# Pooling by small tables on TensorE, and a reordered layer tail, in a four-layer trunk

## The chip, the cores and the metric

One core of a Trainium2 chip runs the whole kernel in one launch. The metric is the device time of that launch in microseconds; the time before is the median of three runs.

## The reference, cut to what matters

384 tokens (128 of a prompt, 256 latent) of width 1024 go through four layers. Layers 0 and 3 mix by attention, layer 1 by pooling, layer 2 by retention; a mixture of experts follows each.

```python
for i in range(DEPTH):                       # 4
    hp = _modulate(_rmsnorm(xp, norm1[i]), mp[0], mp[1])
    hs = _modulate(_rmsnorm(xs, norm1[i]), ms[0], ms[1])
    ...                                      # the mixer of layer i, gated and added
    hp = _modulate(_rmsnorm(xp, norm2[i]), mp[3], mp[4])
    ...
    xp = xp + mp[5] * _moe(hp, *moe_args)
    xs = xs + ms[5] * _moe(hs, *moe_args)

def _pool_mixer(h, w, scale):
    ...
    for gi, win in enumerate(POOL_WINDOWS):  # 2, 4, 8, 16
        lo, hi = gi * POOL_GROUP, (gi + 1) * POOL_GROUP
        start = jnp.clip(t - win // 2, 0, L)
        end = jnp.clip(t + win - win // 2, 0, L)
        mean = (csg[end] - csg[start]) / (end - start)
        outs.append((mean - hf[..., lo:hi]) @ w[gi])
    return jnp.concatenate(outs, axis=-1) * scale
```

## The kernel before

The tokens are three tiles of 128 rows; tile 0 is the prompt. In the experts' stage TensorE works through nine rows of expert work; GpSimd then fetches two expert outputs for each tile from DRAM, VectorE adds them to x (a "take"), adds what TensorE scatters for the overflow units ("units"), and the next layer's norm begins: ScalarE squares, GpSimd takes the inverse root, VectorE and ScalarE scale half a row each, TensorE transposes, and both evacuate into hT with the modulation. In the tail VectorE does the takes of tiles 0 and 1, then the units of both, before the first mean square. In the pooling layer VectorE makes window sums by doubling, divides by the counts and subtracts, group by group, from the padded transposed tokens. TensorE meanwhile multiplies the last five panels of the modulation weights, makes two sets of gate rows, and then projects the pooled tokens in two halves. In layers 2 and 3 TensorE projects tile 0 and only then transposes tiles 1 and 2.

Of the kernel before, what the change touches and what calls it, by code (L numbers as in the profile page):

```python
# [44 lines left out]
PAD = 8  # L45
PW = PAD + SEQ + PAD + PAD + DEC + PAD
POFF = (PAD, 3 * PAD + SEQ, 3 * PAD + SEQ + 128)
WINDOWS = (2, 4, 8, 16)


def shape_constants():
# [31 lines left out]
    cnt = np.ones((4, PW), np.float32)  # L83
    for g, win in enumerate(WINDOWS):
        for off, n in ((POFF[0], SEQ), (POFF[1], DEC)):
            s = np.arange(n)
            cnt[g, off:off + n] = np.clip(s + win - win // 2, 0, n) - np.clip(s - win // 2, 0, n)
    return {"k_base": base, "k_ret": ret, "k_rope": rope, "k_cnt": (np.float32(1) / cnt)}
# [17 lines left out]
def build_trunk(nc, A, O, depth=DEPTH):  # L106
# [71 lines left out]
    def x_scaled(n, t):  # L178
# [15 lines left out]

    (hp, win_a, win_b, icnt), _ = region(("h_padded", [KD, PW]), ("win_a", [2, PW]), ("win_b", [2, PW]),
                                         ("inv_count", [4, PW]), start=mix0)
    (uT,), dn_end = region(("pool_u", [KD, PW]), start=dn2_at)
    assert dn_end <= dn2_at + 2 * size([2, D])
# [35 lines left out]
    ytok = [tmp_row, ybuf[:, 1, :], hgt[:], hg_rows[:, 1, :], tmp_row, hg_rows[:, 0, :]]  # L234
# [183 lines left out]
    def _(sp):  # L418
# [55 lines left out]
        for l in range(depth):  # L474
            f = first_panel["mix", l]
            n = first_panel["end", l] - f
            if l:
                sp.wait_ge(sem("row_gateup"), ROWS * l)
                sp.wait_ge(sem("quads_done"), l)
                if l % 3 == 2:  # L480
                    for s in (f, f + 1):
                        sp.wait_ge(*released(s - 2))
                        load_panel(sp, s, ret_qkv_source(0) if s == f else ret_gate_source(0))
                else:
                    for s in range(f, f + min(n, 2)):
                        load_next(s)
# [19 lines left out]
            else:  # L506
# [5 lines left out]
                elif l == 1:  # L512
                    for idx in range(WOVEN, STATIC_ADA):
                        load_late(idx)
                    last_late = {LATE[(idx - 2) % 3]: idx + 1 for idx in range(STATIC_ADA - 3, STATIC_ADA)}
# [299 lines left out]

    def pe_pool(pe, l):
        f = first_panel["mix", l]
        pe_turn(pe, 2 * l, 1)
        pe_turn(pe, 2 * l, 2)
        for t in range(TILES):  # L820
            pe_hT(pe, 2 * l, t)
        pe.wait_ge(sem("mods_ready"), l + 3)
        for idx in range(WOVEN, STATIC_ADA):
            pe_static_product(pe, idx)
            if idx == WOVEN + 1:
                pe_gate_bc(pe, 2 * l, 2, (0, 1, 2, 3))
            elif idx == STATIC_ADA - 2:
                for i in range(4):
                    pe.wait_ge(sem("gate_bc"), 8 * l + i + 1)
                    pe_broadcast(i, 5, i // 2, i % 2).then_inc(sem("gate_ps"), 1)  # L830
        panel_landed(pe, f)
        for half in range(2):
            if half == 1:
                pe_static_columns(pe, 5)
            if half == 0:
                pe.wait_ge(sem("gate_bc"), 8 * (l + 1))
            pe.wait_ge(sem("pool_u"), 2 * half + 2)
            for t in range(TILES):
                for g in range(2):
                    for c in range(2):  # L840
                        q = 2 * (2 * half + g) + c
                        last = PE.matmul(ps[3 * half + t][:, g * 256:(g + 1) * 256],
                                         uT[:, q, POFF[t]:POFF[t] + 128], panel[f % 2][:, q, 0:256],
                                         start=c == 0, stop=c == 1)
                last.then_inc(sem("proj_done"), 1)
        pe_turn(pe, 2 * l + 1, 0)
# [115 lines left out]
    def pe_route(pe, l):  # L962
# [35 lines left out]
        tokens(2)  # L998
        if l:
            pe_keep_busy(pe, 2)  # L1000
# [177 lines left out]
    def _(pe):  # L1178
# [12 lines left out]
        for l in range(depth):  # L1191
            if l:
                if l > 1:
                    pe_keep_busy(pe, 6)
                pe_turn(pe, 2 * l, 0)
                if l > 1:
                    pe_keep_busy(pe, 2)
# [21 lines left out]
    def hT_out(l, sub, k, t):  # L1219
        if l % 3 == 1 and sub == 0:  # L1220
            return hp[:, k, POFF[t]:POFF[t] + 128]
# [3 lines left out]
    def _(dve):  # L1225
# [65 lines left out]
        def evacuate(l, sub, t):  # L1291
# [3 lines left out]
            for k in range(4):  # L1295
                last = V.tensor_scalar(hT_out(l, sub, k, t), ps[2 * t][:, k * 128:(k + 1) * 128], mod_col(1 + 3 * sub, k, c),
                                       mod_col(3 * sub, k, c), ALU.mult, ALU.add)
            last.then_inc(sem("hT_dve"), 1)

        def residual(l):  # L1300
# [28 lines left out]
            if l % 3 == 1:  # L1329
                root(n, 0)  # L1330
                root(n, 1)
                evacuate(l, 1, 0)
            else:
# [86 lines left out]

        def pool(l):
            dve.wait_ge(sem("cleared"), 2)
            dve.wait_ge(sem("hT_dve"), 3 * (2 * l + 1))
            dve.wait_ge(sem("hT_act"), 3 * (2 * l + 1))
            dve.wait_ge(sem("table_landed"), 16)
            for g, win in enumerate(WINDOWS):
                src = hp[:, 2 * g:2 * g + 2, :]
                bufs, m, lo, hi = (win_a, win_b), 1, 0, PW

                while m < win:  # L1430
                    a, b = (1, 0) if m == 1 else (m // 2, m // 2)
                    lo, hi = lo + a, hi - b
                    dst = bufs[0][:]
                    step(V.tensor_tensor(dst[:, :, lo:hi], src[:, :, lo - a:hi - a], src[:, :, lo + b:hi + b], ALU.add))
                    src, bufs, m = dst, bufs[::-1], 2 * m
                dst = bufs[0][:]
                step(V.tensor_tensor(dst[:, :, PAD:PW - PAD], src[:, :, PAD:PW - PAD],
                                     icnt[:, g:g + 1, PAD:PW - PAD].broadcast_to([128, 2, PW - 2 * PAD]), ALU.mult))
                V.tensor_tensor(uT[:, 2 * g:2 * g + 2, PAD:PW - PAD], dst[:, :, PAD:PW - PAD],
                                hp[:, 2 * g:2 * g + 2, PAD:PW - PAD], ALU.subtract).then_inc(sem("pool_u"), 1)  # L1440
                dve.wait_ge(sem("pool_u"), g + 1)
# [374 lines left out]
        def last_row(l):  # L1816
# [14 lines left out]
            take(l, 2)  # L1831
            take(l, 3)

        def take(l, i):

            t, a = divmod(i, 2)
            dve.wait_ge(sem(f"y_gathered{i}"), 16 * (l + 1))
            V.scalar_tensor_tensor(x[:, t, :], ytok[i], rt[:, 403 + 3 * a + t:404 + 3 * a + t], x[:, t, :],
                                   ALU.mult, ALU.add).then_inc(sem("y_used"), 1)
            dve.wait_ge(sem("y_used"), 2 * TILES * l + i + 1)  # L1840
# [31 lines left out]
        def units_in(l, t, half):  # L1872

            dve.wait_ge(sem("unit_sum"), 2 * (TILES * l + t) + half + 1)
# [12 lines left out]

        def tail(l):

            n = 2 * l + 2  # L1890
            for t in range(2):
                units_in(l, t, 0)
                units_in(l, t, 1)
            mean_square(n, 0)
            if l + 1 == depth:
                take(l, 4)
                mean_square(n, 1)
                final(0)
# [6 lines left out]
            elif (l + 1) % 3 == 1:  # L1905
                take(l, 4)
                mean_square(n, 1)
                scale_low(n, 0)
                take(l, 5)
                scale_low(n, 1)  # L1910
                units_in(l, 2, 0)
                units_in(l, 2, 1)
                evacuate(l + 1, 0, 0)
                mean_square(n, 2)
                evacuate(l + 1, 0, 1)
                scale_low(n, 2)
                evacuate(l + 1, 0, 2)
            else:
                scale_low(n, 0)
                evacuate(l + 1, 0, 0)  # L1920
                take(l, 4)
                take(l, 5)
                units_in(l, 2, 0)
                units_in(l, 2, 1)
                mean_square(n, 1)
                scale_low(n, 1)
                mean_square(n, 2)
                scale_low(n, 2)
                evacuate(l + 1, 0, 1)
# [10 lines left out]
        for l in range(depth):  # L1940
# [9 lines left out]
            elif l % 3 == 1:  # L1950
                pool(l)
            else:
                retention(l)
            if l == 1:
                collect(5)
# [37 lines left out]
            more_quads(dve, more, passes, l)  # L1993
# [4 lines left out]
    def _(act_e):  # L1998
# [33 lines left out]
        def evacuate(l, sub, t, lo=4, hi=KD):  # L2032

            n, c = 2 * l + sub, COND[t]
            if lo == 4:
                e.wait_ge(sem("mods_ready"), l + 3 if n else 2)
                e.wait_ge(sem("hT_ps"), 2 * (TILES * n + t) + 2)
            for k in range(lo, hi):
                last = S.activation(hT_out(l, sub, k, t), ps[2 * t + 1][:, (k - 4) * 128:(k - 3) * 128], ACT.Identity,  # L2039
# [4 lines left out]
        def norm(l, sub):  # L2044
            n = 2 * l + sub
            if sub == 0:
                order = "e0 e1 e2" if n == 0 else "s0 t0 s1 x0 x1 e0 s2 x2 e1 e2" if l % 3 == 1 else "s0 x0 e0 s1 x1 s2 x2 e1 e2"
            elif l % 3 == 1:
                order = "a0 a1 a2 s0 s1 s2 x0 x1 e0 x2 e1 p0 e2 p1 p2"
            else:  # L2050
                order = "a0 s0 x0 c4 a1 s1 e0 x1 a2 s2 f1 x2 g1 p0 e2 p1 p2"
            for what, t in order.split():
# [13 lines left out]
                elif what == "t":  # L2066
                    e.dma_start(icnt[:], A["k_cnt"].rearrange("(o g) w -> o g w", o=1).broadcast_to([128, 4, PW]))\
                        .then_inc(sem("table_landed"), 16)
                elif what == "a":
                    square_low(n, t)  # L2070
                elif what == "c":
                    if l == 0:
# [4 lines left out]
        def gate(n, banks):  # L2077
            into = (gate_bc, moe_gate)[n % 2]
            for c in range(2):
                for half in range(2):  # L2080
                    e.wait_ge(sem("gate_ps"), 4 * n + 2 * c + half + 1)
                    S.activation(into[:, c, half * 512:half * 512 + 512], ps[banks[2 * c + half]][:], ACT.Copy)\
                        .then_inc(sem("gate_bc"), 1)
# [10 lines left out]
        def attention(l):  # L2094
# [20 lines left out]
            for h in range(NQK):  # L2115
                b = ps[4 + h % 3] if h < HEADS else ps[h % 2]
                if h == HEADS and l == 0:
                    gate(0, (0, 1, 2, 3))
                    gate(1, (0, 1, 2, 3))
# [176 lines left out]
        for l in range(depth):  # L2296
# [6 lines left out]
            elif l % 3 == 1:  # L2303
                gate(2 * l, (0, 1, 2, 3))
                gate(2 * l + 1, (0, 1, 2, 3))
                stack_copy(5)
            else:
                retention(l)
            norm(l, 1)
# [109 lines left out]
```

## Time and profile before

| | before |
|---|---|
| time, median of three runs | 1513.16 us (1509.03 to 1514.37) |
| the profiled execution | 1513.5 us, span 1511.7 us |
| TensorE busy | 1421.4 us (94%) |
| VectorE busy | 773.6 us (51%) |
| ScalarE busy | 326.8 us (22%) |
| granted TensorE clock, mean | 0.983 |

TensorE is busy nearly throughout, so a change shows in the time where TensorE stands idle or runs slowly: at the tails of the layers and in the pooling layer. A timeline row gives the start, the duration, the engine, the line, the operation, the output and inputs with the shape and the count, and in brackets the idle time before it with what ended it.

### The profile page before, as it was taken

What the parts mean: (1) busy time and instruction counts of PE and PEld (TensorE: products, weight loads), DVE (VectorE), ACT (ScalarE), POOL (GpSimd) and SP (SyncE); (2) the same over time, 40 slices, a digit from 0 to 9 for tenths busy, and PEclk for the clock granted to TensorE, in tenths of its full rate; (3) what the DMA queues carried; (4) which work ended last, traced back from release to release, by engine and by line L of the source; (5) the groups of instructions that cost most, each with busy time, mean ns of one, the idle gap of its engine ahead of it and who ended that gap; (6) DMA issues with size and microseconds to landing.
All of it is one profiled execution on the core that took longest, in us unless ns stands there. A gap on an engine that the chain in (4) does not pass through costs nothing. (4 is left out here: it accounts for less than half of the span.)

```text
span 1511.7 us, 18113 instructions
## 1 busy us (share of the span) xinstructions
PE 1421.4 (94%) x6557; PEld 734.8 (49%) x6557; DVE 773.6 (51%) x1909; ACT 326.8 (22%) x731; POOL 88.3 (6%) x97
## 2 busy tenths in 40 slices
PE   6998998999779999899999999999999998999996
PEld 3334535444345443466666666445443445554442
DVE  1245204654667544676666666216554475146546
ACT  1105304111333101421111111013111305241111
POOL 0000011000210001000000000000001010110002
PEclk9999999999999999999999999999999998999998
DMA  9979957899896998845555555247998921038995
GB/s 380 406 303 372 421 230 320 350 424 421 340 380 270 423 422 344 290 140 180 177 171 173 170 174 204 100 179 302 423 423 347 390 108 63 9 158 337 423 423 222
DMA packets 124341, 430.56 MB, mean 285 GB/s; under 512 B 7424, under 2 KB 63584, under 8 KB 86752
## 3 DMA queue, kind: packets, MB, share of 16 engines
q1 hardware_dynamic: 108880, 390.64, 66.3%
q10 hardware_dynamic: 11920, 26.24, 4.5%
q0 software_dynamic: 3456, 12.58, 2.4%
q8 instruction: 49, 0.80, 0.2%
q14 instruction: 36, 0.29, 0.1%
HBM read 407.90 MB, written 21.53 MB: 284 GB/s over the span
## 5 line engine op out<-in xcount | busy, mean ns | idle before, releaser
L1031 PE MATMUL bank<-gate_up_weights,hT_gathered 128*64 128x512 f32 (+1 forms) x1280 | 253.7, 593 | 0.0
L864 PE MATMUL bank<-panel,hT 128*128 128x512 f32 x384 | 168.0, 597 | 3.3 <-DMA panel<-in_ret_w_in 2.4
L1031 PEld LDWEIGHTS bank<-gate_up_weights,hT_gathered 128*64 128x64 f32 (+1 forms) x1280 | 81.1, 132 | 164.6 <-issue 164.6
L1045 PE MATMUL bank<-down_weights,actT 128*64 128x512 f32 (+1 forms) x640 | 138.5, 603 | 2.5 <-ACT actT L2258 2.5
L1485 DVE SCALAR_TENSOR_TENSOR ada_sums<-panel,cond_columns,ada_sums 128x384 f32<-128x384 f32 x224 | 121.2, 610 | 0.0
L864 PEld LDWEIGHTS bank<-panel,hT 128*128 128x128 f32 x384 | 73.4, 192 | 92.8 <-issue 88.5
L675 PE MATMUL bank<-panel,hT 128*128 128x512 f32 x240 | 105.1, 595 | 1.8 <-ACT hT L2039 1.8
L675 PE MATMUL bank<-panel,oT 128*128 128x512 f32 x192 | 84.3, 595 | 1.3 <-ACT oT L2162 1.3
L1016 PE MATMUL bank<-h_hi,P 128*128 128x512 f32 x192 | 81.6, 425 | 0.0
L2245 ACT ACTIVATE silu<-bank 128x256 f32<-128x256 f32 x36 | 13.9, 385 | 290.1 <-PE bank L1031 290.1
L1317 DVE TENSOR_TENSOR residual_term<-bank,mixer_gate 128x512 f32<-128x512 f32 x24 | 16.4, 691 | 116.5 <-PE bank L675 71.0
L1016 PE MATMUL bank<-h_lo,P 128*128 128x512 f32 x192 | 75.6, 394 | 0.0
L675 PEld LDWEIGHTS bank<-panel,hT 128*128 128x128 f32 x240 | 44.9, 190 | 60.9 <-issue 58.6
L1045 PEld LDWEIGHTS bank<-down_weights,actT 128*64 128x64 f32 (+1 forms) x640 | 34.8, 130 | 64.2 <-issue 55.6
L1785 DVE COPY h_gathered<-bank 128x512 f32<-128x512 f32 x36 | 24.9, 692 | 78.2 <-PE bank L1016 74.9
L1812 DVE TENSOR_TENSOR y_rows<-bank,gate_of_slot 128x512 f32<-128x512 f32 x64 | 44.3, 692 | 40.0 <-PE bank L1045 37.9
L661 PE MATMUL bank<-panel,cond_columns 128*32 128x512 f32 x432 | 54.2, 623 | 10.7 <-DMA panel<-in_ada_panels 7.6
L675 PEld LDWEIGHTS bank<-panel,oT 128*128 128x128 f32 x192 | 35.8, 190 | 47.1 <-issue 47.1
L1803 DVE TENSOR_TENSOR act<-bank,silu 128x256 f32<-128x256 f32 x32 | 13.6, 425 | 87.2 <-ACT silu L2245 87.2
L873 PE MATMUL bank<-panel,hT 128*128 128x256 f32 x256 | 57.3, 382 | 0.0
L873 PEld LDWEIGHTS bank<-panel,hT 128*128 128x128 f32 x256 | 48.0, 190 | 8.3 <-issue 2.1
L1016 PEld LDWEIGHTS bank<-h_hi,P 128*128 128x128 f32 x192 | 36.0, 188 | 31.5 <-issue 26.0
(351 smaller groups left out, 1964.6 us busy)
## 6 DMA issues: line engine op xcount, KB each, us to landing
gate_up_weights<-in_gate_up_halves SPq DMA_DIRECT2D x144, 1024.0 KB, 13.8
down_weights<-in_down_rows SPq DMA_DIRECT2D x72, 1024.0 KB, 13.7
panel<-in_ada_panels SPq DMA_DIRECT2D x54, 1024.0 KB
panel<-in_w_ada SPq DMA_DIRECT2D x16, 1536.0 KB
ada_panel_third<-in_ada_panels SPq DMA_DIRECT2D x18, 1024.0 KB
y_by_slot<-y_rows ACTq DMA_DIRECT2D x32, 512.0 KB, 8.2
panel<-in_ret_w_in SPq DMA_DIRECT2D x16, 1024.0 KB
panel<-in_attn_w_qkv SPq DMA_DIRECT2D x5, 2048.0 KB
```

The source lines that it names most:

```text
L661: last = PE.matmul(ps[7][32 * g:32 * g + 32, :], cond[:, 2 * g + kk, at:at + 32], src[:, 2 * g + kk, :], start=idx == lo and kk == 0, stop ...
L675: last = PE.matmul(ps[bank][:], lhs(k, t), panel[s % 2][:, k, :], start=k == 0, stop=k == nk - 1)
L864: last = PE.matmul(ps[t][:], hT[:, k, t * 128:(t + 1) * 128], panel[f % 2][:, k, :], start=k == 0, stop=k == KD - 1)
L873: last = PE.matmul(ps[3][:, t * 256:t * 256 + 256], hT[:, k, t * 128:(t + 1) * 128], panel[(f + 1) % 2][:, k, 0:256], start=k == 0, stop=k ...
L1016: last = PE.matmul(ps[half][:], Pm[:, j, t, :], part[:, t, half * 512:half * 512 + 512], start=t == 0 and n == 0, stop=t == TILES - 1 and ...
L1031: last = PE.matmul(ps[2][width * s:width * s + width, :], hg[:, j, k, width * s:width * s + width], gu_ring[w][:, 2 * k // KD, :, k % (KD ...
L1045: last = PE.matmul(ps[6 + half][width * s:width * s + width, :], actT[:, c, width * s:width * s + width], dn_ring[w][:, c, half * 512:half ...
L1317: V.tensor_tensor(tmp[:, m % 2, :], ps[3 * half + t][:], gate_bc[:, COND[t], half * 512:half * 512 + 512], ALU.mult).then_inc(sem("mix_ter ...
L1485: last = V.scalar_tensor_tensor(out, src, cond[:, k, 30 + o:31 + o], out, ALU.mult, ALU.add)
L1785: V.tensor_copy(hgt[:, 512:1024], ps[1][:]).then_inc(sem("row_hgt_dve"), 1)
L1812: V.tensor_tensor(ybuf[:, q % 2, o], ps[6 + half][:], grow[:, o], ALU.mult).then_inc(sem("row_y"), 1)
L2245: S.activation(silu[:], ps[2][:, 0:FE], ACT.Silu).then_inc(sem("row_silu"), 1)
```

## The change

Pooling turns into a matmul. A constant table holds, for each of the four windows, the matrix "mean less identity", 128 rows by two pieces of 136 columns; it is loaded in layer 0. TensorE multiplies the scaled tokens by it, in place of transposing them, so that the banks hold pooled, transposed tokens, and VectorE and ScalarE only scale them on evacuation. The window sums on VectorE, the padded buffers and the memsets go away. The first two modulation panels are multiplied around the turn of tile 2, and the first half of the projection comes before the last three panels. The panel of pooling weights is loaded after two modulation panels instead of before them. VectorE collects the last stack of modulation sums later, within the residual.

In every layer's tail, units and mean square of tile 0 come ahead of the takes of tile 1, the scaled copy of tile 0 comes between those takes, and the buffers that the fetches land in change places; the last fetch waits for the third take. In layers 2 and 3 the evacuation of tile 1 comes ahead of the mean square of tile 2.

```diff
-    ytok = [tmp_row, ybuf[:, 1, :], hgt[:], hg_rows[:, 1, :], tmp_row, hg_rows[:, 0, :]]
+    ytok = [hgt[:], hg_rows[:, 1, :], tmp_row, ybuf[:, 1, :], hg_rows[:, 0, :], tmp_row]
...
     def pe_pool(pe, l):
-        pe_turn(pe, 2 * l, 1)
-        pe_turn(pe, 2 * l, 2)
-        for t in range(TILES):
-            pe_hT(pe, 2 * l, t)
+        pe_pool_turn(pe, l, 0)
+        pe_pool_turn(pe, l, 1)
+        pe_static_product(pe, WOVEN)
         pe.wait_ge(sem("mods_ready"), l + 3)
-        for idx in range(WOVEN, STATIC_ADA):
-            pe_static_product(pe, idx)
...
+        for i, bank in enumerate((0, 1, 4)):
+            pe_broadcast(bank, 2, i // 2, i % 2).then_inc(sem("gate_ps"), 1)
+        pe_pool_turn(pe, l, 2)
+        pe.wait_ge(sem("gate_bc"), 8 * l + 1)
+        pe_broadcast(0, 2, 1, 1).then_inc(sem("gate_ps"), 1)
+        pe_static_product(pe, WOVEN + 1)
         panel_landed(pe, f)
         for half in range(2):
-            if half == 1:
-                pe_static_columns(pe, 5)
             if half == 0:
+                pe.wait_ge(sem("gate_bc"), 8 * l + 4)
+                pe.wait_ge(sem("hT_dve"), TILES * (n + 1))
+            else:
+                pe.wait_ge(sem("hT_act"), TILES * (n + 1))
+                for i in range(4):
+                    pe_broadcast((6, 3, 4, 5)[i], 5, i // 2, i % 2).then_inc(sem("gate_ps"), 1)
+                for idx in range(WOVEN + 2, STATIC_ADA):
+                    pe_static_product(pe, idx)
                 pe.wait_ge(sem("gate_bc"), 8 * (l + 1))
-            pe.wait_ge(sem("pool_u"), 2 * half + 2)
...
+        pe_static_columns(pe, 5)
...
+        def first_tile(l):
+            units_in(l, 0, 0)
+            units_in(l, 0, 1)
+            mean_square(2 * l + 2, 0)
...
+            with dve.Else():
+                first_tile(l)
+                take(l, 2)
+                first_low(l)
+                take(l, 3)
...
         def tail(l):
             n = 2 * l + 2
-            for t in range(2):
-                units_in(l, t, 0)
-                units_in(l, t, 1)
-            mean_square(n, 0)
+            units_in(l, 1, 0)
+            units_in(l, 1, 1)
             if l + 1 == depth:
+                final(0)
+                mean_square(n, 1)
                 take(l, 4)
-                mean_square(n, 1)
-                final(0)
                 take(l, 5)
...
             else:
-                scale_low(n, 0)
                 evacuate(l + 1, 0, 0)
                 take(l, 4)
-                take(l, 5)
-                units_in(l, 2, 0)
-                units_in(l, 2, 1)
                 mean_square(n, 1)
                 scale_low(n, 1)
+                take(l, 5)
+                units_in(l, 2, 0)
+                units_in(l, 2, 1)
+                evacuate(l + 1, 0, 1)
                 mean_square(n, 2)
                 scale_low(n, 2)
-                evacuate(l + 1, 0, 1)
                 evacuate(l + 1, 0, 2)
```

## Rows read from the trace of the kernel before

**Rows 1.** Timeline of TensorE in the pooling layer.

```profile
417.03 6.09 PE L661 MATMUL bank<-panel,cond_columns 128*32 128x512 f32 x32 [2.07 <-ACT h_padded L2039]
...
434.66 1.92 PE L661 MATMUL bank<-panel,cond_columns 128*32 128x512 f32 x16 [1.16 <-DMA panel<-in_ada_panels]
...
442.61 5.43 PE L842 MATMUL bank<-panel,pool_u 128*128 128x256 f32 x24
```

**Rows 2.** Timeline at the first projections of layer 2 and layer 3.

```profile
616.74 8.73 PE L864 MATMUL bank<-panel,hT 128*128 128x512 f32 x16 [2.44 <-DMA panel<-in_ret_w_in]
...
628.09 13.97 PE L864 MATMUL bank<-panel,hT 128*128 128x512 f32 x32 [0.87 <-ACT hT L2039]
...
1190.93 2.64 DVE L1296 TENSOR_SCALAR hT<-bank,mods 128x128 f32<-128x128 f32 x8 [0.70 <-PE bank L596]
...
1193.08 29.42 PE L675 MATMUL bank<-panel,hT 128*128 128x512 f32 x68 [0.88 <-ACT hT L2039]
```

**Rows 3.** Timeline of VectorE at the end, the last addition of the units.

```profile
1503.90 1.29 DVE L1845 TENSOR_TENSOR x<-x,bank 128x512 f32<-128x512 f32 x2
```

More of the change, by code:

```diff
@@ L44 @@
 WIDE_P = 6 * D // WIDE
-PAD = 8
-PW = PAD + SEQ + PAD + PAD + DEC + PAD
-POFF = (PAD, 3 * PAD + SEQ, 3 * PAD + SEQ + 128)
 WINDOWS = (2, 4, 8, 16)
+REACH = max(WINDOWS) // 2
+SPAN = 128 + REACH
 def shape_constants():
@@ L82, in shape_constants, with less_mean @@
     rope = np.ascontiguousarray(rope.transpose(1, 0, 2))
[L83 to L88, printed above, removed]
+    def less_mean(n, win):
+        s = np.arange(n)
+        lo, hi = np.clip(s - win // 2, 0, n), np.clip(s + win - win // 2, 0, n)
+        inside = (s[:, None] >= lo[None, :]) & (s[:, None] < hi[None, :])
+        return inside * (np.float32(1) / (hi - lo).astype(np.float32)) - np.eye(n, dtype=np.float32)
+    pool = [np.concatenate([less_mean(DEC, w)[0:128, 0:SPAN], less_mean(DEC, w)[128:, DEC - SPAN:]], axis=1) for w in WINDOWS]
+    return {"k_base": base, "k_ret": ret, "k_rope": rope,
+            "k_pool": np.ascontiguousarray(np.stack(pool, axis=1)).astype(np.float32)}
 def expert_layouts(inputs):
@@ L483, in _ @@
                         load_panel(sp, s, ret_qkv_source(0) if s == f else ret_gate_source(0))
-                else:
+                elif l % 3 == 0:
                     for s in range(f, f + min(n, 2)):
@@ L514, in _ @@
                         load_late(idx)
+                        if idx == WOVEN + 1:
+                            load_next(f)
                     last_late = {LATE[(idx - 2) % 3]: idx + 1 for idx in range(STATIC_ADA - 3, STATIC_ADA)}
@@ L814, in pe_attention @@
             pe_static_columns(pe, 4)
-    def pe_pool(pe, l):
-        f = first_panel["mix", l]
-        pe_turn(pe, 2 * l, 1)
-        pe_turn(pe, 2 * l, 2)
-        for t in range(TILES):
-            pe_hT(pe, 2 * l, t)
-        pe.wait_ge(sem("mods_ready"), l + 3)
-        for idx in range(WOVEN, STATIC_ADA):
-            pe_static_product(pe, idx)
[L825 to L830, printed above, removed]
+    POOL_BANKS = (2, 3, 6, 5)
@@ new lines, in pe_pool_turn @@
+    def pe_pool_turn(pe, l, t):
+        n = 2 * l
+        xs = x_scaled(n, t)
+        if t == 1:
+            pe.wait_ge(sem("moe_added"), TILES * l)
+        for half, scaled in enumerate(("xs_dve", "xs_act")):
+            pe.wait_ge(sem(scaled), TILES * n + t + 1)
+            for k in range(4 * half, 4 * half + 4):
+                lhs, g = xs[:, k * 128:(k + 1) * 128], k // 2
+                if t == 0:
+                    for lo, at in ((0, 0), (64, SPAN + REACH + 64)):
+                        last = PE.matmul(ps[half][:, k % 4 * 128 + lo:k % 4 * 128 + lo + 64], lhs, pool_m[:, g, at:at + 64],
+                                         start=True, stop=True)
+                    if k % 4 == 3:
+                        last.then_inc(sem("hT_ps"), 1)
+                elif t == 1:
+                    PE.matmul(ps[POOL_BANKS[g]][:, k % 2 * DEC:k % 2 * DEC + SPAN], lhs, pool_m[:, g, 0:SPAN],
+                              start=k % 2 == 0, stop=False)
+                else:
+                    for lo, hi in ((0, 2 * REACH), (2 * REACH, SPAN)):
+                        last = PE.matmul(ps[POOL_BANKS[g]][:, k % 2 * DEC + DEC - SPAN + lo:k % 2 * DEC + DEC - SPAN + hi], lhs,
+                                         pool_m[:, g, SPAN + lo:SPAN + hi], start=False, stop=k % 2 == 1 and hi == SPAN)
+                    if k % 2 == 1:
+                        last.then_inc(sem("hT_ps"), 1)
@@ new lines, in pe_pool @@
+    def pe_pool(pe, l):
+        f, n = first_panel["mix", l], 2 * l
+        pe.wait_ge(sem("table_landed"), 16)
+        pe_pool_turn(pe, l, 0)
+        pe_pool_turn(pe, l, 1)
+        pe_static_product(pe, WOVEN)
+        pe.wait_ge(sem("mods_ready"), l + 3)
+        pe.wait_ge(sem("hT_dve"), TILES * n + 1)
+        pe.wait_ge(sem("hT_act"), TILES * n + 1)
+        for i, bank in enumerate((0, 1, 4)):
[4 more added lines that the diff above has]
+        pe_static_product(pe, WOVEN + 1)
@@ L842, in pe_pool @@
                         last = PE.matmul(ps[3 * half + t][:, g * 256:(g + 1) * 256],
-                                         uT[:, q, POFF[t]:POFF[t] + 128], panel[f % 2][:, q, 0:256],
+                                         hT[:, q, t * 128:(t + 1) * 128], panel[f % 2][:, q, 0:256],
                                          start=c == 0, stop=c == 1)
                 last.then_inc(sem("proj_done"), 1)
+        pe_static_columns(pe, 5)
         pe_turn(pe, 2 * l + 1, 0)
@@ L998, in pe_route @@
         tokens(2)
+        if l == 1:
+            atleast(pe, "ada_mod", len(STACKS))
         if l:
@@ L1194, in _ @@
                     pe_keep_busy(pe, 6)
-                pe_turn(pe, 2 * l, 0)
+                if l % 3 != 1:
+                    pe_turn(pe, 2 * l, 0)
                 if l > 1:
@@ L1217, in mod_col, with hT_out @@
         return mods[:, v * KD + k, c:c + 1]
-    def hT_out(l, sub, k, t):
-        if l % 3 == 1 and sub == 0:
-            return hp[:, k, POFF[t]:POFF[t] + 128]
+    def hT_out(k, t):
         return hT[:, k, t * 128:(t + 1) * 128]
@@ L1295, in evacuate, with pool_prompt, pool_latent @@
             for k in range(4):
-                last = V.tensor_scalar(hT_out(l, sub, k, t), ps[2 * t][:, k * 128:(k + 1) * 128], mod_col(1 + 3 * sub, k, c),
+                last = V.tensor_scalar(hT_out(k, t), ps[2 * t][:, k * 128:(k + 1) * 128], mod_col(1 + 3 * sub, k, c),
                                        mod_col(3 * sub, k, c), ALU.mult, ALU.add)
             last.then_inc(sem("hT_dve"), 1)
+        def pool_prompt(l):
+            n = 2 * l
+            dve.wait_ge(sem("hT_ps"), 2 * TILES * n + 1)
+            for k in range(4):
+                last = V.tensor_scalar(hT_out(k, 0), ps[0][:, k * 128:(k + 1) * 128], mod_col(1, k, 0), None, ALU.mult)
+            last.then_inc(sem("hT_dve"), 1)
+        def pool_latent(l):
+            n = 2 * l
+            for g in range(2):
+                dve.wait_ge(sem("hT_ps"), 2 * TILES * n + 3 + g)
+                for k in range(2 * g, 2 * g + 2):
+                    last = V.tensor_scalar(hT[:, k, SEQ:T], ps[POOL_BANKS[g]][:, k % 2 * DEC:k % 2 * DEC + DEC], mod_col(1, k, 1), None,
+                                           ALU.mult)
+                last.then_inc(sem("hT_dve"), 1)
         def residual(l):
@@ L1332, in residual @@
                 evacuate(l, 1, 0)
+                collect(5)
             else:
@@ L1419, in attention @@
                     maxima(h + 2)
[L1421 to L1441, printed above, removed]
         def decay_tables():
@@ L1872, in units_in @@
         def units_in(l, t, half):
+            dve.wait_ge(sem("y_used"), 2 * (TILES * l + t) + 2)
             dve.wait_ge(sem("unit_sum"), 2 * (TILES * l + t) + half + 1)
@@ L1886, in final, with first_low, unit_passes @@
             last.then_inc(sem("final_ready"), 1)
+        def first_tile(l):
+            units_in(l, 0, 0)
+            units_in(l, 0, 1)
+            mean_square(2 * l + 2, 0)
+        def first_low(l):
+            if l + 1 < depth:
+                scale_low(2 * l + 2, 0)
+        def unit_passes(l):
+            r = passes[l]
+            done = sum(passes[:l]) if l else 0
+            with dve.If(r > 0):
+                take(l, 2)
+                take(l, 3)
+                dve.wait_ge(sem("y_used"), 2 * TILES * l + 4)
+                with dve.Fori(0, r) as p:
+                    more(done + p, p)
+                first_tile(l)
+                first_low(l)
+            with dve.Else():
+                first_tile(l)
+                take(l, 2)
+                first_low(l)
+                take(l, 3)
         def tail(l):
             n = 2 * l + 2
-            for t in range(2):
-                units_in(l, t, 0)
-                units_in(l, t, 1)
-            mean_square(n, 0)
+            units_in(l, 1, 0)
+            units_in(l, 1, 1)
             if l + 1 == depth:
+                final(0)
+                mean_square(n, 1)
                 take(l, 4)
-                mean_square(n, 1)
-                final(0)
                 take(l, 5)
@@ L1907, in tail @@
                 mean_square(n, 1)
[L1908 to L1909 removed]
                 scale_low(n, 1)
[L1911 to L1921 removed]
+                pool_prompt(l + 1)
                 take(l, 5)
@@ L1924, in tail @@
                 units_in(l, 2, 1)
+                mean_square(n, 2)
+                scale_low(n, 2)
+                pool_latent(l + 1)
+            else:
+                evacuate(l + 1, 0, 0)
+                take(l, 4)
                 mean_square(n, 1)
                 scale_low(n, 1)
+                take(l, 5)
+                units_in(l, 2, 0)
+                units_in(l, 2, 1)
+                evacuate(l + 1, 0, 1)
                 mean_square(n, 2)
                 scale_low(n, 2)
-                evacuate(l + 1, 0, 1)
                 evacuate(l + 1, 0, 2)
@@ L1949, in _ @@
                 attention(l)
-            elif l % 3 == 1:
-                pool(l)
-            else:
+            elif l % 3 == 2:
                 retention(l)
-            if l == 1:
-                collect(5)
             residual(l)
@@ L1992, in _ @@
                     finish_mods(l + 1, range(6), l + 4)
-            more_quads(dve, more, passes, l)
+            unit_passes(l)
             tail(l)
@@ L2036, in evacuate @@
                 e.wait_ge(sem("mods_ready"), l + 3 if n else 2)
+                if l and sub == 0:
+                    e.wait_ge(sem("y_used"), 2 * TILES * (l - 1) + 4)
                 e.wait_ge(sem("hT_ps"), 2 * (TILES * n + t) + 2)
             for k in range(lo, hi):
-                last = S.activation(hT_out(l, sub, k, t), ps[2 * t + 1][:, (k - 4) * 128:(k - 3) * 128], ACT.Identity,
+                last = S.activation(hT_out(k, t), ps[2 * t + 1][:, (k - 4) * 128:(k - 3) * 128], ACT.Identity,
                                     bias=mod_col(3 * sub, k, c), scale=mod_col(1 + 3 * sub, k, c))
@@ L2046, in norm @@
             if sub == 0:
-                order = "e0 e1 e2" if n == 0 else "s0 t0 s1 x0 x1 e0 s2 x2 e1 e2" if l % 3 == 1 else "s0 x0 e0 s1 x1 s2 x2 e1 e2"
+                order = "e0 e1 e2" if n == 0 else "s0 x0 s1 x1 u0 s2 x2 b0 b1 b2 v2 b3 v3 m0 m1 m2 m3" if l % 3 == 1 else "s0 x0 e0 s1 x1 s2 x2 e1 e2"
             elif l % 3 == 1:
-                order = "a0 a1 a2 s0 s1 s2 x0 x1 e0 x2 e1 p0 e2 p1 p2"
+                order = "a0 a1 a2 c5 s0 s1 s2 x0 x1 e0 x2 e1 p0 e2 p1 p2"
             else:
@@ L2065, in norm @@
                         .then_inc(sem("logit_parts"), 1)
-                elif what == "t":
-                    e.dma_start(icnt[:], A["k_cnt"].rearrange("(o g) w -> o g w", o=1).broadcast_to([128, 4, PW]))\
-                        .then_inc(sem("table_landed"), 16)
+                elif what == "u":
+                    e.wait_ge(sem("y_used"), 2 * TILES * (l - 1) + 4)
+                    e.wait_ge(sem("hT_ps"), 2 * TILES * n + 2)
+                    for k in range(4, KD):
+                        last = S.activation(hT_out(k, 0), ps[1][:, (k - 4) * 128:(k - 3) * 128], ACT.Copy, scale=mod_col(1, k, 0))
+                    last.then_inc(sem("hT_act"), 1)
+                elif what == "v":
+                    e.wait_ge(sem("hT_ps"), 2 * TILES * n + 3 + t)
+                    for k in range(2 * t, 2 * t + 2):
+                        last = S.activation(hT[:, k, SEQ:T], ps[POOL_BANKS[t]][:, k % 2 * DEC:k % 2 * DEC + DEC], ACT.Copy,
+                                            scale=mod_col(1, k, 1))
+                    last.then_inc(sem("hT_act"), 1)
+                elif what == "b":
+                    gate_half(8 * l + t, gate_bc, t, (0, 1, 4, 0)[t])
+                elif what == "m":
+                    gate_half(8 * l + 4 + t, moe_gate, t, (6, 3, 4, 5)[t])
                 elif what == "a":
@@ L2071, in norm @@
                 elif what == "c":
-                    if l == 0:
+                    if l < 2:
                         stack_copy(t)
@@ L2075, in norm, with gate_half @@
                     square(n, t)
[L2077 to L2083, printed above, removed]
+        def gate_half(done, into, i, bank):
+            e.wait_ge(sem("gate_ps"), done + 1)
+            S.activation(into[:, i // 2, i % 2 * 512:i % 2 * 512 + 512], ps[bank][:], ACT.Copy).then_inc(sem("gate_bc"), 1)
         def pile_copy():
@@ L2117, in attention @@
                 if h == HEADS and l == 0:
-                    gate(0, (0, 1, 2, 3))
-                    gate(1, (0, 1, 2, 3))
+                    for i in range(8):
+                        gate_half(i, (gate_bc, moe_gate)[i // 4], i % 4, i % 4)
                 e.wait_ge(sem("qkT_ps"), NQK * a + h + 1)
@@ L2302, in _ @@
                 attention(l)
[L2303 to L2307, printed above, removed]
+            elif l % 3 == 2:
                 retention(l)
+            if l == 0:
+                e.dma_start(pool_m[:], A["k_pool"]).then_inc(sem("table_landed"), 16)
             norm(l, 1)
@@ L2339, in combine @@
                 if i == 4:
-                    pool.wait_ge(sem("y_used"), 2 * TILES * l + 1)
+                    pool.wait_ge(sem("row_gateup"), ROWS * (l + 1))
                 elif i == 5:
-                    pool.wait_ge(sem("row_gateup"), ROWS * (l + 1))
+                    pool.wait_ge(sem("y_used"), 2 * TILES * l + 3)
                 G.indirect_dma_start(ytok[i], None, y_rows[:],
@@ L2361, in _ @@
                     G.tensor_tensor(of_keys(64, t), of_keys(32, t), hpow[:, 0:KV], ALU.pow).then_inc(sem("qk_rstd"), 1)
-            elif l % 3 == 1:
-                for lo, hi in ((0, POFF[0]), (POFF[0] + SEQ, POFF[1]), (POFF[1] + DEC, PW)):
-                    last = G.memset(hp[:, :, lo:hi], 0.0)
-                last.then_inc(sem("cleared"), 1)
-            else:
+            elif l % 3 == 2:
                 with pool.Fori(0, RH) as h:
```

10 lines of the change are left out of this document (3 added, 7 removed).

## The prediction

> The change acts where TensorE waits: in the pooling layer and at the layers' tails. In the pooling layer TensorE now starts its first product at 417.0 and ends the second half of the projection at 448.0, 31 us later [rows 1]; in between it waits for VectorE's window sums and for panels. Afterwards the window sums are gone, and tile 2's banks should be evacuated at about 419 to 420, since takes, units and norms still come one after another. From there TensorE has one product left to finish, two halves of the projection (5.4 us each), some 2 us of gate rows and three products of 1.9 us [rows 1], about 19 us, which ends at 438 to 440. The later panels are requested earlier, because the first products come earlier, so the wait for a panel should go too [rows 1]. I book 9 us less.
>
> The tails give something back. In layer 2 the first projection waits for its panel, so an earlier tile 0 brings nothing [rows 2]. Evacuating tile 1 ahead of tile 2's mean square puts mean square, root and scaled copy of tile 2 behind a transpose that TensorE issues only after projecting tile 0; an evacuation takes 1.3 us, half of the 2.64 for two tiles [rows 2]. TensorE turns tile 2 before it projects tile 1, so that projection, now at 628.1, starts some 2.5 us later; in layer 3, where tile 0 comes about 1.7 us sooner, the one at 1193.1 starts about 1 us later [rows 2]. At the end VectorE stands idle for tile 0's square, and tile 2's units, now at 1503.9 [rows 3], come about 1 us later. Sum: 9 less 4.5, about 5 us saved.
>
> The strongest way to the other side is that the idle stretch before tile 1's projection drops TensorE's clock, as when 16 matmuls took 8.7 us in layer 2 [rows 2]; twice 4 us more would give about 1516 us.
>
> I predict 1508 us, between 1502.5 and 1513.5. Faster by over 0.5%: 0.29; within: 0.63; slower: 0.08.

## The result and the profile after

The change makes the kernel slower by a third of a per cent.

| | before | after |
|---|---|---|
| time, median of 20 runs | 1513.55 us (1507.16 to 1519.23) | 1517.01 us (1514.70 to 1525.91) |
| ratio to before, 95% interval | 1 | 1.0033 (1.0021 to 1.0044) |
| the profiled execution, span | 1511.7 us | 1517.5 us |
| TensorE busy | 1421.4 us | 1426.9 us |
| VectorE busy | 773.6 us | 753.9 us |
| granted TensorE clock, mean | 0.983 | 0.982 |

VectorE has 20 us less to do, as meant. To see where the time went, the two timelines are cut at the same events: the start of the last down product in an experts' stage, and the start of the first experts' product of the next layer.

| stretch | before, us | after, us | difference |
|---|---|---|---|
| tail of layer 0 and pooling layer | 78.2 | 75.6 | -2.7 |
| tail of layer 1 and retention layer | 439.5 | 442.6 | +3.1 |
| tail of layer 2 and attention layer | 194.2 | 198.3 | +4.1 |
| tail of layer 3, to the end of the span | 23.1 | 25.5 | +2.4 |

The experts' stages of layers 1 and 2 are equal (128.04 us before, 128.04 and 128.06 us after), and the first stretch, up to the tail of layer 0, is 1.1 us shorter in this one execution. So the pooling layer gains less than a third of the 9 us that were booked, and all three later tails lose.

TensorE's timeline after, in the pooling layer, beside [rows 1]:

```profile
405.04 4.83 PE L834 MATMUL bank<-pool_table,x_scaled_in 128*128 128x64 f32 x32 [2.43 <-DVE x_scaled_in L1325]
414.26 3.80 PE L839 MATMUL bank<-pool_table,x_scaled_in 128*128 128x136 f32 x16 [4.39 <-DVE x L1880]
417.99 1.92 PE L662 MATMUL bank<-panel,cond_columns 128*32 128x512 f32 x16
...
421.21 3.73 PE L844 MATMUL bank<-pool_table,x_scaled_in 128*128 128x16 f32 x32
...
427.16 5.45 PE L880 MATMUL bank<-panel,hT 128*128 128x256 f32 x24
...
434.28 5.36 PE L662 MATMUL bank<-panel,cond_columns 128*32 128x512 f32 x48
439.57 5.45 PE L880 MATMUL bank<-panel,hT 128*128 128x256 f32 x24
```

The three products and the second half of the projection run without a wait, as foreseen. But tile 1's pooling product, whose input is scaled by 410.2, waits 4.39 us for VectorE's addition of tile 2's units: one of the banks that it writes holds these units until then. Tile 2's own product therefore starts at 421.2, and VectorE's evacuation of it at 422.3:

```profile
422.30 1.77 DVE L1354 TENSOR_SCALAR hT<-bank,mods 128x256 f32<-128x256 f32 x4 [5.57 <-PE bank L844]
```

From the start of tile 1's product to the end of the projection (414.26 to 445.02) TensorE has no gap at all. Its three pooling products take 12.4 us (4.83, 3.80 and 3.73); the three transposes that they replace took 5.0 us.

TensorE's timeline after, at the change from layer 1 to layer 2:

```profile
595.33 3.64 PE L1086 MATMUL bank<-down_weights,actT 128*32 128x512 f32 x32 [0.77 <-ACT actT L2325]
601.91 7.08 PE L1135 MATMUL bank<-y_rows,logit_parts 128*128 128x512 f32 x12 [2.94 <-issue]
...
615.30 8.80 PE L903 MATMUL bank<-panel,hT 128*128 128x512 f32 x16 [1.97 <-DVE hT L1336]
623.93 1.04 PE L597 MATMUL bank<-const_base,x_scaled_in 128*128 128x128 f32 x8
627.21 1.09 PE L597 MATMUL bank<-const_base,x_scaled_in 128*128 128x128 f32 x8 [2.24 <-DVE x_scaled_in L1325]
628.93 15.67 PE L903 MATMUL bank<-panel,hT 128*128 128x512 f32 x32 [0.62 <-ACT hT L2097]
```

Two things are new beside [rows 2]. The two transposes stand apart, with 2.24 us of idle time between them, as foreseen. And the scatter of the units (L1135) starts 6.58 us after the last down product, idle for 2.94 us with nothing to wait for ("issue"). The kernel before has 3.58 us there, on its own timeline:

```profile
599.14 3.64 PE L1045 MATMUL bank<-down_weights,actT 128*32 128x512 f32 x32 [0.77 <-ACT actT L2258]
602.72 1.13 PE L1094 MATMUL bank<-y_rows,logit_parts 128*128 128x512 f32 x2
604.62 4.56 PE L1094 MATMUL bank<-y_rows,logit_parts 128*128 128x512 f32 x10 [0.78 <-DVE y_rows L1830]
```

The late scatter is also slower: its 12 rows take 7.08 us at a mean granted clock of 0.76, where the kernel before needs 1.13 and 4.56 us at 1.00.

Between the two operations TensorE's program has a branch over the further expert passes, which these inputs never need. The distance from down product to scatter is, at the ends of layers 0, 1, 2 and 3, 4.25, 3.58, 3.72 and 3.57 us before, and 4.02, 6.58, 5.68 and 5.34 us after: the stall is there in every tail but the first.

The timeline of VectorE and GpSimd after, in the tail of layer 0, shows a third thing:

```profile
401.19 0.15 DVE L1321 TENSOR_SCALAR mean_squares<-sum_squares 128x1 f32<-128x1 f32 x1 [1.22 <-ACT x_scaled_in L2072]
401.26 1.28 DVE L1874 SCALAR_TENSOR_TENSOR x<-residual_term,route_scratch,x 128x1024 f32<-128x1024 f32 x1
402.82 0.94 POOL L2408 DMA_INDIRECT residual_term<-y_by_slot,slot_of_token  x1 [7.86 <-DVE x L1874]
403.77 0.60 POOL L2395 TENSOR_TENSOR rstd<-mean_squares,const_base 128x1 f32<-128x1 f32 x1
404.41 0.49 DVE L1325 TENSOR_SCALAR x_scaled_in<-x,rstd 128x512 f32<-128x512 f32 x1 [1.86 <-POOL rstd L2395]
```

The inverse root of tile 0 could start at 401.4. It starts at 403.77, because the last fetch stands ahead of it on GpSimd and waits for the third take. VectorE idles 1.86 us for it. At the end of the kernel, the last addition of the units, beside [rows 3], now stands 17.7 us after the last down product, against 15.3 us before:

```profile
1509.71 1.28 DVE L1880 TENSOR_TENSOR x<-x,bank 128x512 f32<-128x512 f32 x2
```

### The profile page after: what moved, and what is told of

The parts are those of the page before. It is cut to its first block and busy times, and to the rows that moved or that the text cites. A ratio compares the mean times of both kernels' runs of the same rounds, so it can differ in the third digit from the quotient of the medians.

```text
span 1517.5 us, 18215 instructions
## 1 busy us (share of the span) xinstructions
PE 1426.9 (94%) x6613; PEld 742.0 (49%) x6613; DVE 753.9 (50%) x1887; ACT 325.9 (21%) x727; POOL 88.9 (6%) x94
## 5 line engine op out<-in xcount | busy, mean ns | idle before, releaser
L903 PE MATMUL bank<-panel,hT 128*128 128x512 f32 x384 | 169.8, 602 | 2.6 <-DVE hT L1336 2.0
L676 PE MATMUL bank<-panel,hT 128*128 128x512 f32 x240 | 106.5, 602 | 2.2 <-DVE hT L1336 1.6
L1057 PE MATMUL bank<-h_lo,P 128*128 128x512 f32 x192 | 75.6, 394 | 0.0
```

The lines of the kernel that those rows point to most:

```text
L676: last = PE.matmul(ps[bank][:], lhs(k, t), panel[s % 2][:, k, :], start=k == 0, stop=k == nk - 1)
L903: last = PE.matmul(ps[t][:], hT[:, k, t * 128:(t + 1) * 128], panel[f % 2][:, k, :], start=k == 0, stop=k == KD - 1)
L1057: last = PE.matmul(ps[half][:], Pm[:, j, t, :], part[:, t, half * 512:half * 512 + 512], start=t == 0 and n == 0, stop=t == TILES - 1 and ...
```

## The experiments

The theories: (1) the new order of the tail costs the time (tile 1's evacuation ahead of tile 2's mean square, the root behind the fetch); (2) TensorE's stall at the branch costs it. Apart from both, (3) the wait of tile 1's pooling product holds back the pooling layer's gain. All ratios are to the kernel before, run on the same chip. Single executions of one kernel scatter by several us, so verdicts go by the ratios, and single profiles only show where waits stand. The changed kernel was not measured again beside its variants, so a difference between their ratios and its 1.0033 takes that number over from another set of runs.

### Tile 1's evacuation put back

```diff
-                evacuate(l + 1, 0, 1)
                 mean_square(n, 2)
                 scale_low(n, 2)
+                evacuate(l + 1, 0, 1)
                 evacuate(l + 1, 0, 2)
```

> The changed kernel with one order put back: in layers 2 and 3 VectorE evacuates tile 1 after tile 2's mean square and scaled copy, as before. Theory 1 (the order of the tail costs the time): the waits of 2.24 and 2.23 us before the transpose of tile 2 go, tile 1's projection starts some 2.2 us sooner in each of the two layers, and the whole is 4 to 5 us shorter than the changed kernel, about level with the kernel before. Theory 2 (the stall is TensorE's branch over the unused expert passes): the two waits go too, but the late start of the scatter stays at 5 to 6.5 us after the last down product began, and less than half of the loss comes back. Rival (the slow clock alone lengthens the first projections): nothing comes back, since the first projections stay at 8.8 and 7.1 us for 16 matmuls.

Measured: ratio 1.0011 (0.9992 to 1.0029), where the changed kernel has 1.0033. TensorE's timeline with the order put back, in layer 2 and then in layer 3:

```profile
618.61 1.91 PE L597 MATMUL bank<-const_base,x_scaled_in 128*128 128x128 f32 x16
621.41 10.97 PE L903 MATMUL bank<-panel,hT 128*128 128x512 f32 x25 [0.90 <-ACT hT L2097]
...
1183.43 1.91 PE L597 MATMUL bank<-const_base,x_scaled_in 128*128 128x128 f32 x16
1186.24 13.97 PE L676 MATMUL bank<-panel,hT 128*128 128x512 f32 x32 [0.90 <-ACT hT L2097]
```

Both tiles are transposed together again, and the waits of 2.24 and 2.23 us are gone. The scatter stays late (5.89, 4.84 and 6.51 us). The two waits make 4.5 us, 0.3% of the time; the ratios differ by 0.22%, with intervals that still overlap. The time alone fits either theory.

### Tile 0's root ahead of the last fetch

```diff
                 elif i == 5:
+                    inverse_root(2 * l + 2, 0)
                     pool.wait_ge(sem("y_used"), 2 * TILES * l + 3)
...
-            for t in range(TILES):
+            for t in range(1 if l else 0, TILES):
                 inverse_root(2 * l, t)
```

> The changed kernel with tile 0's inverse root put ahead of the last fetch on GpSimd; the fetch still waits for the third take. Theory 1: the root no longer stands behind the fetch, so it starts 0.25 us after the mean square in place of 2.6 us, VectorE's idle time of 1.86 us before tile 0's scaled copy goes at the end of layers 0, 1 and 2, and the whole is 4 to 5 us shorter than the changed kernel; the last tail gains nothing. Theory 2: tile 0 comes sooner, but its first projection in layer 2 is then held by its panel, whose load the branch releases late, so only layers 1 and 3 gain, 3 to 4 us together at most. Rival (the root is late because of GpSimd's own slow start): nothing changes.

Measured: ratio 1.0016 (1.0001 to 1.0031), which cannot be told from the changed kernel. The timeline of VectorE and GpSimd in the tail of layer 0 shows why it brings little:

```profile
398.52 0.15 DVE L1321 TENSOR_SCALAR mean_squares<-sum_squares 128x1 f32<-128x1 f32 x1 [1.21 <-ACT x_scaled_in L2072]
398.60 1.28 DVE L1874 SCALAR_TENSOR_TENSOR x<-residual_term,route_scratch,x 128x1024 f32<-128x1024 f32 x1
398.76 1.56 POOL L2395 TENSOR_TENSOR rstd<-mean_squares,const_base 128x1 f32<-128x1 f32 x1 [5.71 <-DVE mean_squares L1321]
400.35 0.49 DVE L1325 TENSOR_SCALAR x_scaled_in<-x,rstd 128x512 f32<-128x512 f32 x1 [0.47 <-POOL rstd L2395]
400.51 1.19 POOL L2409 DMA_INDIRECT residual_term<-y_by_slot,slot_of_token  x1 [0.19 <-issue]
...
409.60 1.28 DVE L1874 SCALAR_TENSOR_TENSOR x<-residual_term,route_scratch,x 128x1024 f32<-128x1024 f32 x1 [2.67 <-DMA residual_term<-y_by_slot,slot_of_token]
```

VectorE's idle time for the root falls from 1.86 to 0.47 us. But the last take now waits 2.67 us for its rows, where it waited 0.62 us: the last fetch limits tile 2, and it can't go before the third take has emptied its buffer. The expected 4 to 5 us were too much.

### TensorE's branch taken out, in both kernels

```diff
-            more_quads(pe, lambda n, p: pe_more(pe, n), passes, l)
```

> The changed kernel without TensorE's branch over the further expert passes, which are not taken with these inputs; the other engines keep theirs. Theory 2 (TensorE stalls at the branch, in the three last layers, because the code after it now lies elsewhere): the scatter's second half follows the last output rows at once in layers 1, 2 and 3, the panel of layer 2 is asked for 3 to 5 us sooner, and the whole is 5 to 7 us shorter than the changed kernel. Theory 1 (the order of the tail is all): scatter and time stay where they are, within 1 us. Rival (the takes wait for the fetched rows and hold the scatter): the scatter stays as late as now, since VectorE's output rows come no sooner.

> The kernel before without TensorE's branch over the further expert passes, which are not taken with these inputs. Theory 2: the kernel before has no such stall in layers 1 to 3 (there the panel of the next layer is asked for 1.4 to 2 us after the last down product began), so it gains at most 1 us, in layer 0; removing the branch closes most of the gap between the two kernels. If the branch cost both alike, this gains as much as the same cut in the changed kernel, 5 to 7 us, and the gap of 5 us stays.

Measured: 1.0002 (0.9989 to 1.0016) for the changed kernel, apart from its 1.0033 with the branch; 1.0004 (0.9987 to 1.0021) for the kernel before. The branch costs the changed kernel 0.31%, 4.7 us, and the kernel before nothing that can be measured. TensorE's timeline of the changed kernel without it, at the end of layer 2:

```profile
1167.44 3.64 PE L1086 MATMUL bank<-down_weights,actT 128*32 128x512 f32 x32 [0.77 <-ACT actT L2324]
1171.02 1.12 PE L1135 MATMUL bank<-y_rows,logit_parts 128*128 128x512 f32 x2
1172.99 4.56 PE L1135 MATMUL bank<-y_rows,logit_parts 128*128 128x512 f32 x10 [0.85 <-DVE y_rows L1866]
```

The scatter follows at 3.58 us, as in the kernel before, and its second part waits for the output rows alone. It does so in all four tails (3.57 to 3.85 us).

### The kernel before with its code moved

The change adds 56 matrix products to the rows of TensorE (6557 to 6613), ahead of the branches of layers 1 to 3 and behind that of layer 0. Here 28 small multiplications, two rows each, are put into a part of layer 0's branch that never runs.

```diff
             with eng.Fori(0, r) as p:
                 one(done + p, p)
+            if eng is tensor_queue[0] and l == 0:
+                for i in range(28):
+                    PE.matmul(ps[7][:, 0:16], ident, kb[:, 0:16], start=True, stop=True)
```

> The kernel before with 28 small multiplications added to TensorE's code inside layer 0's branch, in the part that is never run with these inputs: nothing more is executed, and TensorE's code of layers 1 to 3 is moved by as many instructions as the change moves it. If the stall is a matter of where the code lies: the scatter starts 5 to 6.5 us after the last down product began in layers 1, 2 and 3, in place of 3.6 to 3.7, and the time rises by 3 to 5 us. Rival (the stall comes from what the tail now does, the new fetch order or VectorE's own branch): the scatter stays at 3.6 to 3.7 us and the time at that of the kernel before.

Measured: the stall appears, the time stays at 1.0004 (0.9986 to 1.0023). From down product to scatter it takes 4.37, 6.56, 6.64 and 6.45 us. TensorE's timeline at the end of layer 1:

```profile
597.87 3.64 PE L1045 MATMUL bank<-down_weights,actT 128*32 128x512 f32 x32 [0.77 <-ACT actT L2264]
604.43 2.17 PE L1094 MATMUL bank<-y_rows,logit_parts 128*128 128x512 f32 x3 [2.92 <-issue]
```

So the place of the code brings the stall, not the new tail. The half of the expectation that spoke of 3 to 5 us did not come out: the interval ends at 0.23%, 3.5 us. What swallows the delay is only in part visible. At the end of layer 1 VectorE does the takes of tile 1 before it needs the scatter, and then waits 0.26, 0.80 and 0.17 us for it, where the changed kernel waits 3.37 and 1.02 us; the first projection there waits for its panel in any case. But at the end of layer 2 the delay passes through: tile 1's projection in layer 3 starts 28.7 us after the last down product in place of 26.4. So it does at the end of the kernel, where the last addition of the units comes 18.1 us after the last down product in place of 15.3:

```profile
1485.01 3.64 PE L1045 MATMUL bank<-down_weights,actT 128*32 128x512 f32 x32 [0.47 <-ACT actT L2264]
1491.46 7.08 PE L1094 MATMUL bank<-y_rows,logit_parts 128*128 128x512 f32 x12 [2.81 <-issue]
...
1503.08 1.28 DVE L1851 TENSOR_TENSOR x<-x,bank 128x512 f32<-128x512 f32 x2
```

Why the twelve runs show no such loss stays open.

### All three costs taken out

The three edits above together, on the changed kernel.

> The changed kernel with all three costs taken out: tile 1 evacuated after tile 2's scaled copy in layers 2 and 3, tile 0's root ahead of the last fetch, and no branch over the unused expert passes on TensorE. If these three hold the loss: the pooling layer's gain of 2.7 us remains, tile 0's first projections start sooner, and the time is 3 to 5 us under the kernel before. Rival (the new order of takes and units loses by itself): level with the kernel before or above it.

Measured: ratio 0.9971 (0.9955 to 0.9987), median 1509.98 us beside 1514.26 us. Without the three the loss is gone. The three single differences (0.22, 0.17 and 0.31%) add up to 0.70%; together they made 0.62%. In its profile the pooling stretch took 78.2 us, so the 2.7 us did not remain in that execution: the last take waited 2.50 us for its rows, and tile 1's pooling product 7.35 us for tile 2's units. No trace shows where the 0.29% against the kernel before were won.

### Tile 1's pooling product split

The helper takes a first and a last block here; a part that begins with block 0 waits for tile 1's units, the other for tile 2's.

```diff
-        pe_pool_turn(pe, l, 1)
+        pe_pool_turn(pe, l, 1, 0, 6)
         pe_static_product(pe, WOVEN)
+        pe_pool_turn(pe, l, 1, 6, KD)
```

> The changed kernel with tile 1's pooling product split: its first six blocks, whose banks tile 2's units do not use, wait for tile 1's units alone, then comes the first modulation product, then the last two blocks behind tile 2's units. If the wait of 4.39 us for tile 2's units is what held the pooling layer's gain at 2.7 us: the stretch from the last down product of layer 0 to the first experts' product of layer 1, now 75.5 us, falls by 3 to 4 us. Rival (VectorE's chain to tile 2's evacuation, or the panels, set the end): it falls by less than 1 us.

Measured: the pooling stretch takes 72.3 us in place of 75.6, the ratio is 0.9984 (0.9963 to 1.0005). TensorE's timeline:

```profile
409.98 3.03 PE L839 MATMUL bank<-pool_table,x_scaled_in 128*128 128x136 f32 x12
412.94 2.97 PE L662 MATMUL bank<-panel,cond_columns 128*32 128x512 f32 x16
415.85 0.73 PE L839 MATMUL bank<-pool_table,x_scaled_in 128*128 128x136 f32 x4
...
417.72 3.73 PE L844 MATMUL bank<-pool_table,x_scaled_in 128*128 128x16 f32 x32
...
436.09 5.45 PE L881 MATMUL bank<-panel,hT 128*128 128x256 f32 x24
```

The wait of 4.39 us is filled by work, and tile 2's product starts 26.2 us after the last down product in place of 29.5. The rival (VectorE's chain or the panels set the end, so that less than 1 us is won) falls. The ratio lies apart from the changed kernel's 1.0033, although the stall at the branch is still there (the scatter comes 6.73, 4.26 and 6.77 us after the down product) and so are the waits of 2.2 us in layers 2 and 3.

## Why the prediction was wrong

The prediction was 1508 us against 1513.2 us before, 9 us won in the pooling layer and 4.5 us lost in the tails; the change measured slower, at a ratio of 1.0033 (1.0021 to 1.0044), about 5 us. The two profiles, cut at the last down product of each layer's experts and at the first experts' product of the next layer, show the stretch with the pooling layer 2.7 us shorter and the three later ones 9.6 us longer (3.1, 4.1 and 2.4).

The main cause of the measured loss is TensorE's stall at the branch over unused expert passes; the prediction had no term for it. With that branch taken out the changed kernel is level with the kernel before (1.0002, 0.9989 to 1.0016), so the branch is worth about 4.7 us; the kernel before gains nothing by the same cut (1.0004, 0.9987 to 1.0021). The stall delays the scatter, TensorE's product that brings in the overflow units, by 1.8 to 3.0 us in three of four tails. It comes from the place of the code: moving the code of the kernel before by as many products, without running one more, brings the same stall (scatter at 6.56 us after the down product in place of 3.58), and there no loss of time was measured (1.0004, 0.9986 to 1.0023). The old tail gave VectorE the two takes of tile 1 (the additions of its fetched expert outputs) before the units of tile 0; the new one puts the units first, so that everything behind them waits for the scatter: 3.37 and 1.02 us at the end of layer 1, against 1.2 us in the old tail with its code moved. That this cover is why the old tail loses no time is not shown: in the traced execution with moved code the last two tails did run 2.2 and 2.7 us later. The Trainium skill, page "Runtime: NRT & Kernel Launch", section "Instruction fetch mechanics", says that a taken branch whose target isn't in the current two-page window forces a fetch by DMA before execution goes on. The runs agree as far as they show: the stall moves with the code and goes with the branch. No run shows the fetch itself.

The second cause is the gain that did not come. Tile 1's pooling product waited 4.39 us for tile 2's units. With only that product split the kernel took 0.9984 (0.9963 to 1.0005) of the time before, with the stall still in it. So either repair alone is enough to bring the kernel level, and the 5 us can't be divided between the two.

Point by point:

- The step "tile 2's banks should be evacuated at about 419 to 420" failed, and with it the 9 us. It followed takes, units and norms, and left out who holds the banks. Tile 1's pooling product writes a bank that still held tile 2's units, and waited 4.39 us for them; tile 2's evacuation began 30.6 us after layer 0's last down product, where the prediction had it at 26 to 27. With that product split, so that six of its eight blocks went ahead, it began at 27.3 us, and the pooling stretch fell by a further 3.3 us, from 75.6 to 72.3 us, a gain of 6.0 us over the 78.2 us before.
- The step "about 19 us" from there to the end of the projection failed as well: it took 22.7 us, with and without the split. It took TensorE to have one product left, but TensorE was still on tile 2's pooling product, which takes 3.73 us. The three pooling products take 12.4 us where the transposes took 5.0, and TensorE had no gap from tile 1's product to the end of the projection.
- That TensorE waits for VectorE's window sums in the kernel before was a misreading. The last sum ended at 435.46, and neither half of the projection waited; the waits were for panels (2.82 and 1.16 us) and 2.07 us for ScalarE's evacuation:

```profile
434.47 0.99 DVE L1439 TENSOR_TENSOR pool_u<-win_a,h_padded 128x800 f32<-128x800 f32 x1
...
436.52 5.45 PE L842 MATMUL bank<-panel,pool_u 128*128 128x256 f32 x24
```

- The step "the wait for a panel should go" was right: no product in the pooling layer waits for a panel, and the last three ran in one piece of 5.36 us.
- The order of evacuation in layers 2 and 3, tile 1 ahead of tile 2's mean square, was right in its mechanism: TensorE waits 2.24 and 2.23 us before tile 2's transpose, where 2.5 us were booked. But with the late scatter tile 1's projection starts 4.7 us later in layer 2 and 4.1 us later in layer 3, counted from the last down product, where 2.5 and 1 us were booked. With the order put back the waits are gone and the ratio reads 1.0011 (0.9992 to 1.0029) in place of 1.0033; the intervals overlap, so the time alone doesn't settle it.
- "Tile 0 comes about 1.7 us sooner" in layer 3 failed. Its first projection started 18.6 us after the last down product, against 16.7 us before: 1.9 us later. The scatter came 2.0 us later, and tile 0's inverse root, on GpSimd behind a fetch that waits for the third take, started 2.6 us after the mean square. That step had followed VectorE's order and not GpSimd's. With the root ahead of the fetch VectorE's wait at the end of layer 0 fell from 1.86 to 0.47 us, but the last take then waited 2.67 us for the fetched rows, and the ratio of 1.0016 (1.0001 to 1.0031) can't be told from the change's.
- The end was booked at 1 us and lost 2.4 us. Without the branch it lost 1.4 us in its profile, so the stall accounts for about 1 us of it.
- The clock, the prediction's way to the other side, did fall, but by less than the 4 us a layer that it named. Over the first 7 us of tile 1's projection the mean granted clock was 0.76 in layer 2 and 0.79 in layer 3, after the wait for tile 2, where it was 1.00 before; in layer 2 these 32 rows took 15.67 us in place of 13.97. The scatter behind the stall ran at 0.76 too at the ends of layers 1 and 2. Over the whole span the mean moved only from 0.983 to 0.982. The waits in layers 2 and 3 and the clock alone do not make the kernel slower: without the branch, with the same waits, it is level.

With tile 1 evacuated late again, the root ahead of the fetch and the branch taken out, the kernel is faster than before: 0.9971 (0.9955 to 0.9987). So the change can win, and in the two profiles its tails gave away more than its pooling layer won. What makes the clock and the time of the attention layer vary between executions (191 to 200 us from the last down product to the experts) stays open.

## What to carry to other kernels

Before an operation is moved forward in one engine's order, list all that it then waits for: the banks of the tile behind it, the queue of the small engine that makes its scalar, and the engine that feeds it. Work that moves to the busiest engine costs time there, also where it relieves another: 12.4 us of pooling products stand in TensorE's way here in place of 5.0 us of transposes. Work that stands ahead of a late input can cover its delay; taking it away exposes it. A branch that is never needed can stall TensorE by some 2 to 3 us depending on where the code lies, so after any edit ahead of it the start of the operation behind it is worth a look.

## What the hardware showed that was not expected

- The place of TensorE's code can decide whether a skipped branch stalls it: with 28 unexecuted multiplications added earlier, the scatter behind the branch came 6.45 to 6.64 us after the last down product in place of 3.57 to 3.72 us. The size varies otherwise too: in three traces with the changed kernel's TensorE code as it is (the changed kernel, the one with the evacuation put back and the one with the root put first) it came after 4.84 to 7.16 us in these tails.
- TensorE's clock fell in the operation behind the stall: after 2.94 us of idle time the scatter's 12 rows ran at a mean granted clock of 0.76 and took 7.08 us, where they took 5.69 us at 1.00 in the kernel before.
- GpSimd's root of 128 numbers takes 0.55 to 0.60 us alone, and 1.56 us where it starts just behind a take of 1.28 us on VectorE (398.60 and 398.76 in the kernel with the root put first); it ended 0.44 us after the take did. The Trainium skill, page "GPSIMD Engine Reference", section "1. Specifications", says that GpSimd's SBUF interfaces are shared with VectorE and contend with its instructions that have two SBUF inputs, as a take has; the trace agrees.
